# Expert weights of an MoE layer in transfers of three and six slabs, and a second expert in single slabs

**Profile.** One profiled execution on the slowest core, in us unless ns is written; L12 is line 12 of the kernel. 1 busy time (PEld: TensorE's weight loads), 2 busy tenths in 40 slices (PEclk: granted clock), 3 DMA queues, 4 the chain that ended last, 5 costly groups with the idle time before them and its releaser, 6 DMA issues.

```text
span 1550.2 us, 30747 instructions
## 1 busy us (share of the span) xinstructions
PE 1498.7 (97%) x13926; PEld 936.6 (60%) x13926; DVE 555.5 (36%) x672; ACT 430.5 (28%) x549; POOL 82.5 (5%) x122
## 2 busy tenths in 40 slices
PE   7999999999999999999999999999899999999778
PEld 6788888788888887888335353353433533534224
DVE  5755576655567664666300101011010110010101
ACT  5557654544446557553000000000000000000000
POOL 4211100000002111001000000000000000000000
PEclk9999999999999999999999999999999999999998
DMA  8555454665665645678999999999999999999996
GB/s 273 177 152 167 146 165 153 233 185 175 203 189 177 183 145 155 228 273 333 394 392 409 386 430 426 428 427 427 431 426 431 426 429 428 426 430 426 431 427 253
DMA packets 84226, 480.37 MB, mean 310 GB/s; under 512 B 11073, under 2 KB 13185, under 8 KB 63873
## 3 DMA queue, kind: packets, MB, share of 16 engines
q1 hardware_dynamic: 82464, 474.67, 79.2%
q0 software_dynamic: 1632, 3.74, 0.8%
HBM read 477.34 MB, written 1.05 MB: 309 GB/s over the span
## 4 chain that ended last, share of the span: by engine, by line
PE 83%; DMA 12%; DVE 2%; POOL 2%; issue 1%; ACT 0%; SPq 0%; DVEq 0%; POOLq 0%
PE pa L2103 26%; PE ps L2103 17%; PE pa L1973 13%; PE pa L1975 12%; PE pa L1974 12%; DMA exp_raw<-in_moe_slabs 11%; DMA w_raw<-in_w_mem_kv 1%; DVE w_lo L1276 1%; POOL hrs L801 1%; POOL head_gains L730 0%; PE ps L1898 0%; PE ps L2276 0%; PE ps L2097 0%; PE pa L2008 0%; PE pa L1963 0%
## 5 line engine op out<-in xcount | busy, mean ns | idle before, releaser
L2103 PE MATMUL pa<-exp_raw,xf 128*32 128x512 f32 (+1 forms) x5120 | 491.9, 541 | 20.8 <-DMA exp_raw<-in_moe_slabs 18.4
L2103 PEld LDWEIGHTS pa<-exp_raw,xf 128*32 128x32 f32 x5120 | 163.1, 110 | 326.8 <-issue 266.8
L1276 DVE TENSOR_TENSOR w_lo<-w_raw,w_hi 128x1024 fp32r<-128x1024 f32 x226 | 274.2, 1231 | 122.3 <-ACT w_hi L921 113.6
L921 ACT ACTIVATE w_hi<-w_raw 128x1024 fp32r<-128x1024 f32 (+1 forms) x228 | 236.9, 1053 | 147.4 <-PE pa L1975 145.4
L2103 PE MATMUL ps<-exp_raw,hf 128*32 128x256 f32 x4384 | 245.2, 382 | 13.7 <-DMA exp_raw<-in_moe_slabs 12.1
L1973 PE MATMUL pa<-w_hi,r 128*128 128x512 f32 x600 | 239.8, 400 | 1.9 <-DVE r L1311 1.8
L1843 DVE TENSOR_TENSOR hs<-pa,hs 128x768 f32<-128x768 f32 (+3 forms) x32 | 23.7, 741 | 587.4 <-ACT hs L1239 587.4
L1974 PE MATMUL pa<-w_lo,r 128*128 128x512 f32 x600 | 234.0, 390 | 0.0
L1975 PE MATMUL pa<-w_hi,r 128*128 128x512 f32 x600 | 234.0, 390 | 0.0
L2103 PEld LDWEIGHTS ps<-exp_raw,hf 128*32 128x32 f32 x4384 | 143.4, 111 | 119.1 <-issue 15.0
L1239 ACT ACTIVATE hs<-pa 128x768 f32<-128x768 f32 (+3 forms) x32 | 20.4, 637 | 664.2 <-PE pa L2103 664.2
(11 more groups left out here) (270 smaller groups left out, 816.6 us busy)
## 6 DMA issues: line engine op xcount, KB each, us to landing
exp_raw<-in_moe_slabs SPq DMA_DIRECT2D x89, 3072.0 KB, 33.7
exp_raw<-in_moe_slabs SPq DMA_DIRECT2D x67, 1024.0 KB, 7.0
w_raw<-in_w_in SPq DMA_DIRECT2D x104, 512.0 KB, 4.4
w_raw<-in_ff_w_gate_up SPq DMA_DIRECT2D x44, 512.0 KB, 4.4
w_raw<-in_ff_w_down SPq DMA_DIRECT2D x22, 512.0 KB, 4.1
w_raw<-in_w_mem_kv SPq DMA_DIRECT2D x16, 512.0 KB, 5.4
w_raw<-in_w_out SPq DMA_DIRECT2D x16, 512.0 KB, 4.1
w_raw<-in_w_br_sb SPq DMA_DIRECT2D x8, 512.0 KB, 3.6
```

What stands on the lines that cost most here:

```text
L921: act.activation(dst, raw, ACT.Copy).then_inc(hi_ready, 1)
L1276: dve.tensor_tensor(dst, raw, hi.bitcast(F32), ALU.subtract)\
L2103: return pe.matmul(dst, a, b, start=start, stop=stop, skip_group_check=True)
```

**Starting point.**

- time, median of 3 runs: 1552.01 us (1551.46 to 1553.9)
- the profiled execution's own time: 1552.85 us
- its span in the profile: 1550.2 us
- TensorE busy: 1498.7 us, 97%
- VectorE busy: 555.5 us, 36%
- ScalarE busy: 430.5 us, 28%
- queue of SyncE: 474.67 MB, 79.2% of 16 engines' span
- three-slab transfers: 89 of 3072 KB, median 33.7 us from issue to landing
- single slabs into `exp_raw`: 67 of 1024 KB, median 7.0 us

**Task.**

```python
def swiglu(h, w_gate_up, w_down):
    gt, up = jnp.split(h @ w_gate_up, 2, axis=-1)
    return (jax.nn.silu(gt) * up) @ w_down

def moe_swiglu(h, w_router, w_gate_up, w_down):
    ...
    top_val, top_idx = lax.top_k(logits, TOP_K)
    top_w = jax.nn.softmax(top_val, axis=-1)
    combine = jnp.sum(jax.nn.one_hot(top_idx, N_EXPERTS, dtype=jnp.float32) * top_w[..., None], axis=1)
    ...
    for e in range(N_EXPERTS):
        y = y + combine[:, e:e + 1] * swiglu(t, w_gate_up[e], w_down[e])
    return y.reshape(b_, s_len, dm)
```

**Modification.** The layout in DRAM is now a concatenation of runs: in each 21 slabs one run of three and three runs of six, where a run holds, for each partition, its slabs side by side (24 or 48 KB). From the third expert on, a run is one transfer. The second expert comes singly to its end, so that 84 slabs instead of 63 go through the 22 slots. In the loop of the eighth expert, the last run of six still comes as six single slabs.

```diff
-SINGLE = EXP_SLABS + EXP_RAW
-END = EXP_SLABS - 2 * LOAD
+SINGLE_SLOTS = 2
+SINGLE = SINGLE_SLOTS * EXP_SLABS
+RUNS = (3, 6, 6, 6)
+RUN_AT = [sum(RUNS[:n]) for n in range(len(RUNS))]
+LOADS = [(turn * EXP_RAW + at, n) for turn in range(2) for at, n in zip(RUN_AT, RUNS)]
+END = LOADS[-1][0]
...
-            elif j % LOAD == 0:
-                pe.wait_ge(more_ready[j % EXP_RAW // LOAD], load_ready(i, j))
+            elif j % EXP_RAW in RUN_AT:
+                pe.wait_ge(more_ready[RUN_AT.index(j % EXP_RAW)], load_ready(i, j))
+
+        def slab_run(expert, j, n):
+
+            at, run = [x for x in LOADS if x[0] <= j < sum(x)][0]
+            part = moe_slabs[expert, at * P * EXP_SLAB:(at + run) * P * EXP_SLAB]
+            part = part.rearrange("e (p a n) -> (e p) a n", p=P, a=run)[:, j - at:j - at + n, :]
+            return part.rearrange("p a n -> p (a n)")
...
-            def expert_slabs(e, i, first=0):
+            def expert_slabs(e, i):
                 end = EXP_SLABS if type(i) is int else END
-                for j in range(first, end, LOAD):
-                    sp.wait_ge(slab_used, i * EXP_SLABS + (PRE + j + LOAD - EXP_RAW))
-                    n, at = j % EXP_RAW, place(i, j)
-                    sp.dma_start(exp_raw[:, at:at + LOAD, :].rearrange("p a n -> p (a n)"),
-                                 moe_slabs[bass.ds(e, 1), j // LOAD]
-                                 .rearrange("e p a n -> (e p) (a n)"))\
-                        .then_inc(more_ready[n // LOAD], 16)
+                for j, n in LOADS:
+                    if j >= end:
+                        continue
+                    sp.wait_ge(slab_used, i * EXP_SLABS + (PRE + j + n - EXP_RAW))
+                    at = place(i, j)
+                    sp.dma_start(exp_raw[:, at:at + n, :].rearrange("p a n -> p (a n)"),
+                                 slab_run(bass.ds(e, 1), j, n))\
+                        .then_inc(more_ready[RUN_AT.index(j % EXP_RAW)], 16)
...
-            single_slabs(e, 1, range(EXP_RAW))
-            expert_slabs(e, 1, EXP_RAW)
-            for i in range(2, len(BLOCKS_AT)):
+            single_slabs(e, 1, range(EXP_SLABS))
+            for i in range(SINGLE_SLOTS, len(BLOCKS_AT)):
...
-    slabs = slabs.reshape(EXPERTS, EXP_SLABS // LOAD, LOAD, P, EXP_SLAB)
-    return np.ascontiguousarray(slabs.transpose(0, 1, 3, 2, 4))
+    runs = [slabs[:, at:at + n].transpose(0, 2, 1, 3).reshape(EXPERTS, -1) for at, n in LOADS]
+    return np.ascontiguousarray(np.concatenate(runs, axis=1))
```

More of the change, by code:

```diff
@@ L360, in trunk @@
         first_ready = [sem(f"first_ready{i}") for i in range(FIRST_RAW)]
-        more_ready = [sem(f"more_ready{i}") for i in range(EXP_RAW // LOAD)]
+        more_ready = [sem(f"more_ready{i}") for i in range(len(RUNS))]
         end_ready = [sem(f"end_ready{i}") for i in range(EXP_SLABS - END)]
@@ L367, in load_ready @@
             if type(i) is int and i < len(BLOCKS_AT):
-                return 16 * (rounds * (i - 1) + j // EXP_RAW)
-            known = rounds * (len(BLOCKS_AT) - 1) - 1
+                return 16 * (rounds * (i - SINGLE_SLOTS) + j // EXP_RAW + 1)
+            known = rounds * (len(BLOCKS_AT) - SINGLE_SLOTS)
             each = sum(n < END for n in range(j % EXP_RAW, EXP_SLABS, EXP_RAW))
@@ L629, in first_slabs @@
                     n = (PLACES.index(j) - TURN) % FIRST_RAW
-                    sp.dma_start(exp_slots[j], moe_slabs[0, n // LOAD, :, n % LOAD, :])\
+                    sp.dma_start(exp_slots[j], slab_run(slice(0, 1), n, 1))\
                         .then_inc(first_ready[n], 16)
@@ L636, in single_slabs @@
                     sp.wait_ge(slab_used, i * EXP_SLABS + (PRE + j + 1 - FIRST_RAW))
-                    sp.dma_start(exp_slots[place(i, j)], moe_slabs[bass.ds(e, 1), j // LOAD, :, j % LOAD, :]
-                                 .rearrange("e p n -> (e p) n"))\
+                    sp.dma_start(exp_slots[place(i, j)], slab_run(bass.ds(e, 1), j, 1))\
                         .then_inc(first_ready[(i * EXP_SLABS + j) % FIRST_RAW], 16)
-            def expert_slabs(e, i, first=0):
+            def expert_slabs(e, i):
                 end = EXP_SLABS if type(i) is int else END
-                for j in range(first, end, LOAD):
-                    sp.wait_ge(slab_used, i * EXP_SLABS + (PRE + j + LOAD - EXP_RAW))
-                    n, at = j % EXP_RAW, place(i, j)
-                    sp.dma_start(exp_raw[:, at:at + LOAD, :].rearrange("p a n -> p (a n)"),
-                                 moe_slabs[bass.ds(e, 1), j // LOAD]
-                                 .rearrange("e p a n -> (e p) (a n)"))\
-                        .then_inc(more_ready[n // LOAD], 16)
+                for j, n in LOADS:
[6 more added lines that the diff above has]
+                        .then_inc(more_ready[RUN_AT.index(j % EXP_RAW)], 16)
                 for j in range(end, EXP_SLABS):
                     sp.wait_ge(slab_used, i * EXP_SLABS + (PRE + j + 1 - EXP_RAW))
-                    sp.dma_start(exp_slots[place(i, j)], moe_slabs[bass.ds(e, 1), j // LOAD, :, j % LOAD, :]
-                                 .rearrange("e p n -> (e p) n"))\
+                    sp.dma_start(exp_slots[place(i, j)], slab_run(bass.ds(e, 1), j, 1))\
                         .then_inc(end_ready[j - END], 16)
```

**Forecast.** The prediction took the kernel to be bound by its weight stream from about 860 us to the end. Its terms, -6 + 3 - 3 + 5 = -1 us, gave 1551 us, with a range of 1543 to 1559.

**After the run.** The kernel needs nearly the same time, 0.24% more.

The changed kernel takes 1556.31 us (median of 11 runs, 1554.78 to 1557.43), beside 1552.33 us for the kernel before (median of 11 runs on the same chips). The ratio is 1.0024, with a 95% interval of 1.0015 to 1.0033: 4.0 us slower. The profiled execution took 1556.75 us; its span is 1555.0 us, 4.8 us longer than the span before.

What follows compares the result with a forecast made beforehand.

Steps and rivals of the forecast that it cites:

- the tail: Near the end: six slabs land together 14.6 us before the end, with some 23 us of work following; taken as +5 us.
- the larger packets: In the weight stream: 210 slabs in sixes take 505 us, not 513; perhaps half is left; taken as -6 us.
- The step from single slabs to runs of three: At 850 to 870 us the DMA idled 3 us; an expert later, with slots drained, those come back: -3 us.
- the second half of the second expert in single slabs: In the second expert, 21 slabs turn single, costing 2 to 4 us more; taken as +3 us.
- the 33 ns of the forecast: Fixed cost of each DMA packet, taken from 328 ns for 8 KB and 917 ns for 24 KB.
- The forecast rate of 436: In the weight stream: packets of 48 KB would take about 1.80 us each, giving 436 GB/s.
- TensorE has spare time: In a stretch of three-slab transfers the DMA engines are always busy at 429 GB/s and TensorE has time to spare.
- The route to slower that the prediction named: 24 KB packets already run at the port's rate, nothing is gained, the tail stays: 1558 us; slower by over 0.2% had chance 0.28.

**Why the prediction was wrong.**

The forecast was 1551 us, with no change or a small gain as the likeliest; measured were 1556.3 us beside 1552.3 before, 4.0 us slower. The main cause of the loss is the tail. In the changed kernel the last run of six slabs landed as one piece at 1524.5 us. TensorE then had 22.7 us of work left and ended its matmuls on slabs 7.7 us after the last slab was there, where it had ended 2 us after it. With runs of three near the end, and the rest of the change kept, the kernel took 1551.0 us: 5.3 us of the loss are the tail's.

The forecast had this tail, at 5 us. What failed is what it set against it: it credited the larger packets with 6 us, where the runs leave 1 to 3, and it had no term for DMA engines that wait for free slots, which cost 2 us.

Point by point:

- **The tail, forecast +5 us.** Right in mechanism and size: 5.3 us between two kernels that differ in this alone, and 5.7 us between the last landing and the end in the traces (15.49 against 9.75).
- **The step from single slabs to runs of three, forecast -3, and the second half of the second expert in single slabs, forecast +3.** Before, that step left the DMA engines idle at 850 to 870 us (share 0.85); together 0 was forecast. With these two alone (runs of three from the third expert on) the kernel took 1550.1 us, 2.2 us faster. In the trace of the changed kernel, counted by the bytes moved, the stream was 3.8 us ahead of the kernel before once the idle time was gone, and the singles took 1.4 us of it back. So the singles were priced too high, for the reason that follows.
- **Larger packets, forecast -6 us: a step that failed.** It took the cost of an 8 KB packet from a stretch with a DMA share of 0.98 and 392 GB/s. But there the transfers waited for TensorE to free slots, and little was queued. In the changed kernel a single slab landed 7.4 us after its issue at 780 to 850 us and 16.7 us after it at 870 to 900 (medians), and the same 8 KB packets moved 401 and 419 GB/s, both at a share of 1.01. The mean packet was recorded at 328 ns in the first stretch and 315 ns in the second, though the medians are 309 and 312: with little queued, 5.5% of the packets took over 350 ns, against 0.2%. The share doesn't tell. Medians over the changed kernel's trace are 312, 914 and 1818 ns for 8, 24 and 48 KB. So a doubled packet saves 2 x 914 - 1818 = 10 ns, 0.55%, and not the 33 ns of the forecast. Each engine carries 8 packets of a run, and 35 runs of six make 35 x 8 x 10 ns = 2.8 us. Measured, 21 runs of six (none near the end or where the slots are full) took the kernel from 1550.1 us to 1548.9, 1.2 us, likely rather than shown.
- **The ceiling.** The Trainium skill, "DMA: Bandwidth & Descriptors", section "Where 436 GB/s comes from", puts the ports of SBUF at 435 GB/s. The forecast rate of 436 lay at that ceiling. The trace stayed a little below it over long stretches, with 428 for runs of three and 431 mostly for runs of six (both 900 to 1220 us); the median packet of 48 KB makes 433. Stretches of 30 us scatter up to 438, since a packet counts whole where it starts.
- **The stall: a term that was missing.** The forecast counted the transfers' sizes and not what has to be free before one is issued. It said that TensorE has spare time in a stretch of three-slab transfers; in the row it names for that stretch, 1160 to 1200 us, TensorE was busy 40.00 of 40.00 us. While TensorE worked on two experts of three blocks in a row (2.58 us for a slab, against 2.42 by DMA), the slots were nearly full, and runs of six waited for six free slots: at 1220 to 1380 us the DMA share was 0.97 and the rate 405 GB/s, where they had been 1.00 and 428. With runs of three in the two experts loaded then, the time fell by 2.0 us, and by 2.1 where the end had runs of three in both kernels. It is less than the 9 us by which the count of bytes moved fell behind, since engines that were ahead of the slowest did most of the waiting. Those two comparisons price runs of six in these two experts only: with runs of three there the rate came back to 421 and 420 GB/s, not to 428.

The sum as the runs have it: -2.2 for the second expert singly, between -1 and -3 for the packets, +5.3 for the tail and +2 for the stall give +2 to +4, where +4.0 was measured; each of these differences is known to some 1.5 to 2 us. The forecast was short by the 2 us of the stall and by some 3 to 5 us on the packets. Against that stand 2 us for the singles and the idle time before them, which it had put at nothing. The route to slower that the prediction named, nothing gained by the packets and the tail kept (1558 us; 1557 by the forecast's own terms), came nearest, but in part by luck: it had neither the stall nor the gain of the singles, which nearly cancel.

With both costs of the runs of six taken away as far as these kernels go (runs of three where the slots are full and near the end) the kernel took 1548.9 us, ratio 0.9972 (0.9963 to 0.9982) to the kernel before.

**What to carry to other kernels.**

A larger transfer is paid for at both ends: it is issued only when all of its slots are free, and its consumer starts only when all of it has landed. So count the slots that are free where the consumer is slower than the stream, and count the work that is left after the last large landing. Sizes can differ along a stream: here runs of six for the third to the fifth expert did no net harm (1548.9 us with them, 1550.1 with runs of three throughout). To price the fixed cost of a packet, take packets from a stretch in which the queue is deep: a busy share of 1.00 doesn't say that the engines run at their full rate.

**What the runs showed of the hardware.**

- The sixteen DMA engines finish one steady stream at different times: in the kernel before, the first finished its part of the last slab 14.3 us before the last one did (14.4 us with runs of three throughout). Eight engines ended within 1.5 us of the first and the other eight 12.6 to 14.3 us after it. The trace points to the loading of instructions as the cause. The lag grows in steps of about 1.5 us, one engine at a time: over the 80 three-slab transfers from slab 90 to slab 330 there are 58 such steps, and in that time 59 packets of 16 KB started in the queue of kind "instruction" (q8). No run takes these packets away, so the cause is not shown by experiment.
- Once the engines that are ahead have finished, the mean rate falls: 262 GB/s at a share of 0.64 at 1524 to 1532 us in the kernel before. A stall brings the engines together: 2.2 us of spread at slab 261 of the changed kernel, inside the stall, and 3.0 at slab 273. So a stall of the mean costs the end less than it seems, as long as there is spread to use up.
- The busy share of the DMA engines was 1.01 both at 401 GB/s and at 419 GB/s with the same 8 KB packets; the difference is in how long a packet was recorded, a mean of 328 ns at 780 to 850 us and 315 ns at 870 to 900.
